# Tile 1's first half interleaved with tile 0's second half in the forward pass of a hybrid encoder layer

## The edit

`mix` is cut into `amix` (the first 38 pieces) and `bmix` (the other 64). In the forward pass `amix(1)` is put beside pieces 23 to 63 of `bmix(0)`, and the whole of `up(0)` beside pieces 3 to 53 of `bmix(1)`. From tile 2 on the order is as before.

Since two tiles are now in work at once, tile 0's second half gets other homes: its merged values, memory probabilities and gate values lie in `act_` and `cv` (buffers of the feed-forward part, not in use then), and its normed values in `nF` in place of `nT`. The plan of the `mix` weights is sorted by first use, so tile 1's loads for `amix` stand among tile 0's. The load of tile 1's normed input waits for tile 0's last gate in place of its last memory scores. Some waits are moved to match. No arithmetic is added or taken away.

```diff
-    first = mix(0)
+    first = amix(0)
     together(scan(0), (first, spread(N_A1, N_S, 1, N_S)))
-    downs = {}
-    for t in range(NT):
-        if t == 0:
-            for _ in first:
-                pass
-            continue
-        others = []
-        if t > 1:
-            others.append((downs[t - 2], spread(N_D - EARLY_D, N_M, 8, 27)))
-        if t:
-            others.append((up(t - 1), [a + b for a, b in zip(spread(24, N_M, 6, B0), spread(24, N_M, B0 + 18, B0 + 52))] if t == 1 else [a + b for a, b in zip(spread(12, N_M, 27, B0), spread(N_U - 12, N_M, B0 + 18, B0 + 52))]))
-            downs[t - 1] = down(t - 1)
-            others.append((downs[t - 1], spread(EARLY_D, N_M, B0 + 56, N_M)))
-        together(mix(t), *others)
+    for _ in first:
+        pass
+    together(bmix(0), (amix(1), spread(B0, N_B, 23, N_B)))
+    downs = {0: down(0)}
+    together(bmix(1), (up(0), spread(N_U, N_B, 3, 54)), (downs[0], spread(EARLY_D, N_B, 58, N_B)))
+    for t in range(2, NT):
+        downs[t - 1] = down(t - 1)
+        together(itertools.chain(amix(t), bmix(t)), (downs[t - 2], spread(N_D - EARLY_D, N_M, 8, 27)),
+                 (up(t - 1), [a + b for a, b in zip(spread(12, N_M, 27, B0), spread(N_U - 12, N_M, B0 + 18, B0 + 52))]),
+                 (downs[t - 1], spread(EARLY_D, N_M, B0 + 56, N_M)))
...
+    MG0, PM0 = act_[:, 0:8, :], act_[:, 8:16, :]
...
+    TH0 = [flat(act_[:, 16 + 2 * i:18 + 2 * i, :]).bitcast(F32) for i in range(3)] + [cv[:, i, :] for i in range(3)]
+    mg = lambda t: MG if t else MG0
+    pm = lambda t: PM if t else PM0
+    th = lambda t: TH if t else TH0
+    nM = lambda t: nT if t else nF
+    rdm = lambda t, hd: MT[:, hd % 2, :] if t else cv[:, hd % 2, :]
...
-    m_plan = [(t, n) for t in range(NT) for n in M_ITEMS]
...
+    m_plan = sorted(((t, n) for t in range(NT) for n in M_ITEMS), key=lambda item: first_use(*item))
...
# ScalarE
-        def mix(t):
+        def amix(t):
             for hd in range(4):
                 table(SILU)
                 act_w.wait_ge(*of("fz", 0, t, hd))
+                if t == 1:
+                    act_w.wait_ge(*of("og", 0, 3))
                 act.activation(KK[:, hd, :], ps_of("fz", 0, t, hd)[:, :], AF.Tanh, scale=0.5).then_inc(*sig("th", 0, t, hd))
                 yield
             for hd in range(4):
                 table(SILU)
                 act_w.wait_ge(*of("gr", t, hd))
+                if t == 1:
+                    act_w.wait_ge(*of("yr", 0, 7))
...
# SyncE
         def load_nt(t):
-            sp_w.wait_ge(*of("ms2", t - 1, 3, 1))
+            sp_w.wait_ge(*(of("ms2", t - 1, 3, 1) if t > 1 else of("gt", 0, 7, 1)))
             sp.dma_start(out=nT[:], in_=nts_d[t]).then_inc(*dma("nld", t))
...
+        def bmix(t):
+            for n in range(B0, N_M):
+                if n - B0 in b_ends:
+                    load_m()
+                if n == B0 + 24 and t == 0:
+                    load_nt(1)
```

More of the change, by code:

```diff
@@ L165, in build_consts @@
     return np.ascontiguousarray(np.concatenate([np.asarray(a, np.float32) for a in parts], axis=1))
+import itertools
 class Table:
@@ L236, in together, with weave @@
     assert all(len(pace) == i + 1 for _, pace in others), (main, i + 1)
-def weave(NT, norm, back, gates, scan, prep, mix, up, down):
+def weave(NT, norm, back, gates, scan, prep, amix, bmix, up, down):
     prepare = prep()
@@ L410, in emit @@
     P_ITEMS = [f"{n}{i}" for n in ("wk", "wv", "wqT", "wo") for i in range(4)]
-    m_plan = [(t, n) for t in range(NT) for n in M_ITEMS]
     f_plan = [("p", n) for n in P_ITEMS] + [(t, n) for t in range(NT) for n in F_ITEMS]
-    cast_m = lambda n: n < len(m_plan) and m_plan[n][0] == 0 and m_plan[n][1][0] not in "GV"
+    cast_m = lambda n: 0 <= n < len(m_plan) and m_plan[n][0] == 0 and m_plan[n][1][0] not in "GV"
     cast_f = lambda n: n < len(f_plan) and f_plan[n][0] == 0
     pe_w, act_w, dve_w, pool_w, sp_w = (Waiter(e) for e in (nc.tensor, nc.scalar, nc.vector, nc.gpsimd, nc.sync))
+    A_FIRST = {f"{n}{i}": 4 * m + 2 * i for m, n in enumerate(("fz", "gr", "q")) for i in range(2)}
+    B_FIRST, a_ends, b_ends = {}, set(range(1, N_A1, 2)), set()
+    merged = {}
+    for n, (kind, j, side) in enumerate(MERGE):
+        name = f"g{j}" if kind == "g" else f"y{j // 2}"
+        B_FIRST.setdefault(name, n)
+        merged[name] = n
+    b_ends.update(merged.values())
+    for i in range(4):
+        for name, n in (("wout", 25), ("G", 39), ("VO", 51)):
+            B_FIRST[f"{name}{i}"] = n + 2 * i
+            b_ends.add(n + 2 * i + 1)
     place = {}
@@ L426, in counted @@
         return pieces
-    weave(NT, counted("norm", N_N), counted("back", N_P), counted("gates", N_G), counted("scan", N_S), counted("prep", N_PREP), counted("mix", N_M), counted("up", N_U), counted("down", N_D))
+    weave(NT, counted("norm", N_N), counted("back", N_P), counted("gates", N_G), counted("scan", N_S), counted("prep", N_PREP), counted("amix", B0), counted("bmix", N_B), counted("up", N_U), counted("down", N_D))
     here = [None]
@@ L442, in marked, with first_use @@
         return pieces
+    def first_use(t, name):
+        if name in A_FIRST:
+            return place[("amix", (t,), A_FIRST[name])]
+        return place[("bmix", (t,), B_FIRST[name])]
+    m_plan = sorted(((t, n) for t in range(NT) for n in M_ITEMS), key=lambda item: first_use(*item))
     bank_of = {}
@@ L708, in mix @@
                 yield
+        def bmix(t):
+            m_rhs = lambda k: nM(t)[:, k, :]
             item = {}
@@ L729, in mix @@
                 pe_w.wait_ge(*of("mrg", t, 7))
-                group(bank(("wo", t, j), 1, ("h1", t, j))[:, :], wt, (j % 2) * 1024, lambda k: MG[:, k, :]).then_inc(*sig("wo", t, j))
+                group(bank(("wo", t, j), 1, ("h1", t, j))[:, :], wt, (j % 2) * 1024, lambda k: mg(t)[:, k, :]).then_inc(*sig("wo", t, j))
                 used_by[use] = ("wo", t, j)
@@ L734, in mix @@
             yield
-            norm_sum(("mem", t), lambda k: k, n_rhs)
+            norm_sum(("mem", t), lambda k: k, m_rhs)
             yield
@@ L744, in den @@
                     pe_w.wait_ge(*of("pm", t, hd, mc))
-                    ins = pe.matmul(ps[:, :], cs("ones1"), PM[:, 2 * hd + mc, :], start=mc == 0, stop=mc == 1)
+                    ins = pe.matmul(ps[:, :], cs("ones1"), pm(t)[:, 2 * hd + mc, :], start=mc == 0, stop=mc == 1)
                 ins.then_inc(*sig("md", t, hd))
@@ L752, in mix @@
                 pe_w.wait_ge(*of("nrm", ("mem", t), 7))
-                group(bank(("ms2", t, hd, mc), 1 - mc, ("pm", t, hd, mc))[:, :], wt, mc * 1024, n_rhs).then_inc(*sig("ms2", t, hd, mc))
+                group(bank(("ms2", t, hd, mc), 1 - mc, ("pm", t, hd, mc))[:, :], wt, mc * 1024, m_rhs).then_inc(*sig("ms2", t, hd, mc))
                 used_by[use] = ("ms2", t, hd, mc)
@@ L766, in mix @@
                 pe_w.wait_ge(*of("pmn", t, 3, 1))
-                group(bank(("vo", t, j), 1, ("h2", t, j))[:, :], wt, (j % 2) * 1024, lambda k: PM[:, k, :]).then_inc(*sig("vo", t, j))
+                group(bank(("vo", t, j), 1, ("h2", t, j))[:, :], wt, (j % 2) * 1024, lambda k: pm(t)[:, k, :]).then_inc(*sig("vo", t, j))
                 used_by[use] = ("vo", t, j)
@@ L830, in pe_program @@
         pe_w.wait_ge(*of("con"))
-        weave(NT, marked("norm", norm), marked("back", back), marked("gates", gates), marked("scan", scan), marked("prep", prep), marked("mix", mix), marked("up", up), marked("down", down))
+        weave(NT, marked("norm", norm), marked("back", back), marked("gates", gates), marked("scan", scan), marked("prep", prep), marked("amix", amix), marked("bmix", bmix), marked("up", up), marked("down", down))
     def act_program():
@@ L1051, in mix @@
                         act_w.wait_ge(*of("osum", t, 3))
+                        if t == 0:
+                            act_w.wait_ge(*of("gvst1", "VO", 3))
                     act_w.wait_ge(*of("gt", t, j, side))
-                    act.activation(TH[2 * (j % 3) + side], ps_of("gt", t, j, side)[:, :], AF.Tanh, scale=0.5).then_inc(*sig("tg", t, j, side))
+                    act.activation(th(t)[2 * (j % 3) + side], ps_of("gt", t, j, side)[:, :], AF.Tanh, scale=0.5).then_inc(*sig("tg", t, j, side))
                 yield
@@ L1060, in mix @@
                     act_w.wait_ge(*of("gt", t, 7, 1))
-                    act.activation(nT[:, j, :], hk(t, j), AF.Square).then_inc(*sig("sq", ("mem", t), j))
+                    act.activation(nM(t)[:, j, :], hk(t, j), AF.Square).then_inc(*sig("sq", ("mem", t), j))
                 yield
@@ L1075, in recip @@
                     act_w.wait_ge(*of("mrg", t, 7))
-                rd = MT[:, hd % 2, :]
+                rd = rdm(t, hd)
                 act.activation(rd, ps_of("md", t, hd)[:, :], AF.Ln).then_inc(*sig("mln", t, hd))
@@ L1086, in mix @@
                         act_w.wait_ge(*of("ms2", t, hd, mc))
```

(46 more changed lines are left out.)

## The computation

```python
n = rms_norm(h, norm_mix)
# token_mixers: one input projection, then
#   A) gated linear recurrence, forward and backward, 4 heads of 128, chunks of 64
#   B) sliding-window attention (|i-j| <= 128), 8 query heads, 2 key heads, sinks, rotary
y_rec = (norm(o_f + o_b) * silu(g_r)) @ w_br_rec
y_att = window_gqa_sink(qa, ka, va, sink) @ w_br_att
h = h + (sigmoid(gate_r) * y_rec + sigmoid(gate_a) * y_att) @ w_out
# memory cross-attention: 4 heads over 256 memory rows
h = h + softmax(rms_norm(h) @ w_q @ K.T / 16) @ V @ w_o
# channel mixing, d_ff 2816
u, g = split(rms_norm(h) @ w_up)
h = h + (silu(conv3(g) + conv_b) * u) @ w_down
out = rms_norm(h, final_norm)
```

## Baseline

| | before |
|---|---|
| time, median of 3 (lowest to highest) | 2859.32 us (2800.98 to 3053.55) |
| time of the profiled execution | 2797.72 us |
| span of the slowest core | 2796.7 us |
| mean granted TensorE clock, by core | 0.925 to 0.928 |
| TensorE busy | 2366.2 us (85%) |
| VectorE busy | 1575.9 us (56%) |
| ScalarE busy | 1353.8 us (48%) |
| chain that ended last | PE 63%, DVE 15%, issue 9%, ACT 6%, DMA 6% |
| HBM | 378.98 MB read, 77.07 MB written |

### One profiled run, no edit

One profiled execution on the slowest core, in us unless ns is written; L12 is line 12 of the kernel. 1 busy time (PEld: TensorE's weight loads), 2 busy tenths in 40 slices (PEclk: granted clock), 3 DMA queues, 4 the chain that ended last, 5 costly groups with the idle time before them and its releaser, 6 DMA issues.

```text
span 2796.7 us, 39930 instructions; the slowest of 8 cores (2779.0 to 2796.7 us)
## 1 busy us (share of the span) xinstructions
PE 2366.2 (85%) x12217; PEld 1099.4 (39%) x12448; DVE 1575.9 (56%) x2458; ACT 1353.8 (48%) x2295; POOL 69.4 (2%) x188
## 2 busy tenths in 40 slices
PE   2688886579599979997999799989998999899996
PEld 1344443234244334443444344334443444444443
DVE  1777765734654475457555754565457555755351
ACT  2666664524644454545354535453545364536231
POOL 0000000010000100000000000000000000000000
PEclk9889988599799999998999999989999999899998
DMA  8545537496477665454545554455445544453553
GB/s 193 135 137 142 142 103 162 113 217 175 96 187 186 181 162 189 131 152 118 188 131 153 124 191 131 149 130 187 137 136 142 176 147 123 128 181 119 120 154 98
DMA packets 161947, 417.19 MB, mean 149 GB/s; under 512 B 25296, under 2 KB 48592, under 8 KB 159568
## 3 DMA queue, kind: packets, MB, share of 16 engines
q1 hardware_dynamic: 149936, 373.13, 44.4%
q0 software_dynamic: 11808, 41.49, 9.4%
HBM read 378.98 MB, written 77.07 MB: 163 GB/s over the span
## 4 chain that ended last, share of the span: by engine, by line
PE 63%; DVE 15%; issue 9%; ACT 6%; DMA 6%; DVEq 0%; SPq 0%; ACTq 0%; POOL 0%; POOLq 0%
PE ps L485 54%; DVE sb_BQ L1238 2%; PE ps L577 2%; DVE sb_nT L1214 2%; ACT L841 2%; PE ps L692 2%; PE ps L494 1%; DMA sb_mring<-wscr 1%; DVE sb_h L1214 1%; DMA sb_mring<-wall 1%; PE ps L523 1%; DVE sb_W L1307 1%; DVE sb_X L1389 1%; DVE sb_MT L1223 1%; DMA sb_rsF<-pos 1%
## 5 line engine op out<-in xcount | busy, mean ns | idle before, releaser
L485 PE MATMUL ps<-sb_nF,sb_fring 128*128 128x512 bf16 x2753 | 660.7, 389 | 15.8 <-DMA sb_fring<-wscr 7.3
L485 PE MATMUL ps<-sb_nT,sb_mring 128*128 128x512 bf16 x2263 | 532.4, 386 | 48.8 <-DVE sb_nT L1214 33.7
L485 PEld LDWEIGHTS ps<-sb_nF,sb_fring 128*128 128x128 bf16 x2816 | 277.8, 100 | 349.2 <-issue 41.4
L485 PEld LDWEIGHTS ps<-sb_nT,sb_mring 128*128 128x128 bf16 x2304 | 226.5, 99 | 328.8 <-issue 70.0
L485 PE MATMUL ps<-sb_act,sb_fring 128*128 128x512 bf16 x1373 | 325.5, 385 | 6.8 <-POOL sb_act L1710 4.4
L841 ACT ACT_TABLE_LOAD x178 | 228.4, 1283 | 37.0 <-PE ps L494 32.5
L1499 DVE TENSOR_TENSOR sb_act<-sb_cv,ps 128x510 bf16<-128x510 f32 x176 | 120.2, 683 | 177.5 <-ACT sb_cv L1130 138.3
L485 PEld LDWEIGHTS ps<-sb_act,sb_fring 128*128 128x128 bf16 x1408 | 138.0, 99 | 166.1 <-issue 17.6
L1019 ACT ACTIVATE sb_PT<-ps 128x512 bf16<-128x512 f32 (+1 forms) x192 | 100.9, 585 | 140.8 <-PE ps L679 140.7
L1130 ACT ACTIVATE sb_cv<-sb_cv 128x510 f32<-128x510 f32 x176 | 111.9, 636 | 87.1 <-DVE sb_cv L1490 86.4
L877 ACT CAST sb_S<-sb_W 128x512 bf16<-128x512 f32 x128 | 79.2, 618 | 149.5 <-DVE sb_W L1307 137.5
(11 more groups left out here) (186 smaller groups left out, 2978.5 us busy)
## 6 DMA issues: line engine op xcount, KB each, us to landing
sb_mring<-wscr SPq DMA_DIRECT2D x154, 512.0 KB, 4.0
sb_fring<-wscr SPq DMA_DIRECT2D x154, 512.0 KB, 3.8
sb_fring<-wscr SPq DMA_DIRECT2D x112, 352.0 KB, 3.1
sb_mring<-gvscr SPq DMA_DIRECT2D x64, 512.0 KB, 4.5
sb_h<-x SPq DMA_DIRECT2D x28, 1024.0 KB, 10.1
sb_fring<-wall POOLq DMA_DIRECT2D x38, 512.0 KB, 7.3
out<-sb_h SPq DMA_DIRECT2D x14, 1024.0 KB, 9.8
sb_mring<-wall POOLq DMA_DIRECT2D x22, 512.0 KB, 9.4
```

Source lines behind the costliest of these rows:

```text
L485: ins = pe.matmul(ps, wt[:, o:o + 128], rhs(k), start=start and k == 0, stop=stop and k == nk - 1)
```

## A guess before measuring

Cast weight loads bound the part before 605 us; chains of small steps cause TensorE's idle time from 605 to 955 us. Stretches of 120 and 202 us make 322 against 350 us: 2770 us from 2798 us, range 2735 to 2810 us.

## Measured

The kernel with the change takes 2784.5 us in the median of 6 runs (2774.89 to 3100.18), the kernel before on the same chip 2801.13 us (2797.09 to 3053.55). The kernel before's runs of 2859.32 and 3053.55 us and the two of the changed kernel near 3100 us are a disturbance of the chip and stand in no comparison; without them the means are 2799.9 us (4 runs) and 2780.1 us (4 runs), 19.8 us apart.

A forecast was written before the change was run, and what follows sets the result against it.

The forecast's parts named there:

- That the gain is some tens of microseconds and not more: From 605 to 955 us: no work removed, 322 against 350 us, 28 us saved.
- The steady tiles from the third on: Tiles after 955 us: the change doesn't touch them.
- The paired stretch, "about 120 us": Tile 0's second-half tail beside tile 1's first half: 89.7 us of TensorE work plus waits, about 120 us.
- a third more for waits: Tile 0's second-half tail beside tile 1's first half: waits add a third to 89.7 us of TensorE work.
- That the two parts' steps stand in one order on every engine, and that this costs waits: Tile 0's second-half tail beside tile 1's first half: both lean on VectorE, 26.3 and 74.9 us, hence a third for waits.
- The last stretch, "202 us": Tile 1's second half with the whole up-projection: 197.5 us, less some 5 us, plus some 9 us idle.
- The work had been put at 192.5 us: Tile 1's second half with the whole up-projection: TensorE work of 197.5 us, less some 5 us for the clock.
- the idle time had been put at 9 us: Tile 1's second half with the whole up-projection: some 9 us of the earlier 14.0 us idle remain.
- The risk named, stalls behind cast up-projection weights: Loads stall TensorE behind a four-slot ring, chains wait for each other: stretches 145 and 265 us, kernel 2858 us.
- 0.83 was worked out: DMA share in tile 1's second half with the whole up-projection: 168 of 202 us, from 0.73 before.
- That what lies ahead of the paired stretch stays as it was: Before 605 us: bound by cast weight loads at DMA share 0.88, unchanged.

## Looking back

### Why the prediction was right in direction, and where a step missed

The change made the kernel 0.7% faster: from 2801.13 to 2784.5 us in the medians, with a ratio of 0.9929 (0.9904 to 0.9955), or 19.8 us between the means of undisturbed runs. The prediction said 2770 us from 2798 us, 28 us saved: the right way, and about 8 us too much.

**The main cause.** Two stretches in which TensorE waits most, tile 0's output projection and memory attention and tile 1's projections, window attention and recurrence, fill each other's gaps. Run one after the other, with all else as in the change, they took 153.1 us (mean of eight cores, from TensorE's last matmul of tile 0's gates to tile 1's first gate matmul); paired they take 133.4 us. Of these 19.7 us, 7.0 us are lost again in the stretch behind them, where TensorE now waits 4.9 us for tile 1's recurrence output. Over the whole stage (first forward gate scan of tile 0 to that of tile 2, mean of eight cores: 479.8 us before, 460.1 us with the change) pairing is worth 12.8 us, since the kernel without it needs 472.8 us. The other 7.0 us come with the rest of the change, above all with moving the whole up-projection beside tile 1's second half, where TensorE is now busy 196.0 of 208.0 us; that the move alone makes them isn't shown.

**That the gain is some tens of microseconds and not more: right.** No work was removed: the stage has the same 1814 matmuls, and the gain is 11.0 us of idle time and 9.1 us of busy time, at a higher granted clock, in one stage out of a 2.8 ms kernel. The steady tiles from the third on kept their 276 to 278 us each (means of eight cores), as forecast.

**The paired stretch, "about 120 us": mis-sized.** It took 132 us, from 603 to 735 us on the slowest core. The sum had taken TensorE's work (89.7 us, measured 93.8 us) and a third more for waits (30 us, measured 38.2 us). The work was hardly off: the old window began at 605 us, behind some 3 us of tile 0's output projection, and that core's profile lacks 7 of the 524 matmuls. The term that failed is the waits: they were put at a third without a row for it, and no new one was looked for. There is one: tile 1's first projection needs tile 1's normed input, the buffer is free only when tile 0's last gate has read it, and the load (1 MB) sits behind a store of a cast weight in SyncE's order. TensorE stood 10.1 to 15.3 us for it, 13.6 us in the mean. With that wait gone, by letting those projections read tile 0's input, the stage was 449.1 us, 11.0 us shorter: 30.7 us saved in place of 19.7 us. So this wait alone is larger than the shortfall of 8 us against the forecast. It could be seen in the diff, which ties the load to tile 0's last gate, two pieces before its first use; what the trace after adds is that the load was issued 8.3 us after that gate and then took 8.4 us (means of eight cores).

**That the two parts' steps stand in one order on every engine, and that this costs waits: right, and dearer than it needed to be.** VectorE worked through tile 1's four gate chains before it scaled tile 0's memory norm, and TensorE waited 14.7 us for the scaling, against 8.5 us before. With tile 1's gate sums and attention put after the scaling that wait was 6.7 us and the stage 449.6 us, 10.5 us shorter; 4.2 us of that lie in the paired stretch and 6.4 us in the last one, where TensorE's wait for tile 1's recurrence output fell from 4.9 to 1.5 us. So the pairing is held back by where pieces stand, and not by the total of VectorE's work alone; which piece is worth how much isn't shown.

**The last stretch, "202 us": the total right, in part by luck.** On the slowest core it ran from 735 us to the place that was 955 us before, 10.3 us ahead of tile 2's first gate scan, which is now at 943.0 us: 197.7 us; the mean of eight cores is 200.5 us. Two misses of its terms offset each other. The work had been put at 192.5 us and took 185.6 us there (188.3 us in the mean of the six complete cores), at a granted clock of 0.98 (0.97 on most cores); the idle time had been put at 9 us and is 12.0 us, with 4.9 us in it for tile 1's recurrence output, a wait that pairing brought.

**The risk named, stalls behind cast up-projection weights: it didn't come.** The DMA engines' share in the last stretch is 0.85 where 0.83 was worked out, and TensorE has no wait for a weight there. That what lies ahead of the paired stretch stays as it was came true as well: from the stage's start to the end of tile 0's gates it takes 115.9 us against 115.2 us.

### What to carry to other kernels

When two chains are woven together, look first at what the second needs at its very first step: a buffer handed over from the first chain makes a load that can't be early, and a wait that holds the load's length and its place in the queue (13.6 us here, half of the gain that was forecast). Look as well at what follows the two and needs the second chain's last result at once (4.9 us here). Then look at the in-order engine that both share, and put the second chain's long runs of small steps behind the step of the first on which TensorE waits: one line of pacing was worth 10.5 us, as much as the load, though only a part of it by way of the step that it was written for. Measure a local change by marks inside the trace on all cores; a stage of 460 us with a spread of 5 us on either side shows what medians of a 2.8 ms kernel barely do.

### What the runs showed of the hardware

Moving a load forward in its queue gave only part of the time back. Issued 8.3 us after tile 0's last gate, behind a store that waited for a cast load, the 1 MB load took 8.4 us; issued 0.7 us after it, with a cast load still in flight, it took 12.9 us (means of eight cores), so the wait fell from 13.6 to 10.5 us. With the load put some 73 us after that gate, with no cast load in flight on the slowest core, it took 5.8 us. The Trainium skill, page "DMA: Bandwidth & Descriptors", section "Queues, rings and completion order", says that each DMA engine takes turns between the queue rows that have work, packet by packet. By that rule the load shares the engines with the cast loads from its first packet on; the longer time agrees with it, and no run here separates it from other contention.

Nearly half of the gain in the stage goes with the clock. With the same matmuls in the stage, TensorE's busy time fell from 380.9 to 371.8 us while its idle time fell from 99.7 to 88.7 us (means of the cores with complete records). With the two stretches one after the other it was 379.7 us. Over the stage the granted clock was 0.86 before, 0.87 with the change and 0.85 without the pairing (means of eight cores). Tile 1's first half alone ran at a granted clock of 0.66, between the levels of 1.2 and 2.4 GHz in the mean, with TensorE busy 52.5 of 83.6 us; paired with tile 0's matmuls the clock was 0.86.

ScalarE's table loads fell from 178 to 162 of 1.283 us each, as the up-projection's Silu no longer alternates with the attention's Exp of tile 1 (with the up-projection moved and no pairing there are 164): 16 of them are 20.5 us, most of the fall of ScalarE's busy time in the stage (226.8 us on core 5 before, 203.1 us on core 3 after). The Trainium skill, page "ScalarE: Activation LUTs", section "What ACT_TABLE_LOAD costs", gives about 1283 ns for the load, as the trace has it. How much of the 7.0 us that the kernel without the pairing still gains is due to this, no run shows.
